# Triangular inverse of a DeltaNet block: levels 1 to 4 as four 32x32 diagonal tiles, level 5 as 32x32 corners

## The diff under test

Levels 1 to 4 are computed as four 32x32 diagonal tiles of a head and stored in 128 columns for each half (Tq, Uq, Xq, Mq, Bq), masks and identity block too. At level 4 the results are also written into Th (64x64 blocks of T) and U. Level 5 computes only the 32x32 corners: X and PU for both 64x64 blocks, PT for the upper one. Level 6 is as before, reading Th and writing Xh.

```diff
 # TensorE
             def blocks(name, lhsT, rhs, t):
                 open_bank(pe, name)
                 for h in range(HEADS):
-                    s = slice(HALF_P * h, HALF_P * h + HALF_P)
-                    for rows in halves():
-                        mm = pe.matmul(bank_of(name)[rows, s], lhsT[rows, t, s], rhs[rows, t, s], start=True, stop=True)
+                    s = slice(QUARTER * h, QUARTER * h + QUARTER)
+                    for rows in quarters():
+                        mm = pe.matmul(bank_of(name)[rows, s], lhsT[rows, t, s], rhs[rows, t, s], start=True, stop=True,
+                                       tile_position=(rows.start, rows.start))
                 ended(mm, name)
+            def corners(name, source, out, terms, n=2):
+                open_bank(pe, name)
+                for h in range(HEADS):
+                    for r in range(n):
+                        rows = quarters()[2 * r + out]
+                        lhsT, rhs = terms(h, quarters()[2 * r], quarters()[2 * r + 1], r)
+                        mm = pe.matmul(bank_of(name)[rows, QUARTER * h:QUARTER * h + QUARTER], lhsT, rhs, start=True, stop=True,
+                                       tile_position=(quarters()[2 * r + source].start, rows.start))
+                ended(mm, name)
...
+                    elif widen:
+                        corners(f"X{level}_{t}", 0, 1, lambda h, q0, q1, r: (in_full(Bm, q0, t, h, q1), by_quarter(Tq, q0, t, h)))
                     else:
                         pe.wait_ge(S["mask_ready"], TT * (level - 1) + t + 1)
-                        blocks(f"X{level}_{t}", Mb, Tb, t)
+                        blocks(f"X{level}_{t}", Mq, Tq, t)
...
+                    elif widen:
+                        corners(f"PT{level}_{t}", 1, 1, lambda h, q0, q1, r: (in_full(U, q1, t, h, q1), by_quarter(Xq, q1, t, h)), 1)
+                        corners(f"PU{level}_{t}", 1, 0, lambda h, q0, q1, r: (by_quarter(Xq, q1, t, h), in_full(U, q1, t, h, q1)))
                     else:
-                        blocks(f"PT{level}_{t}", Ub, Xb, t)
-                        blocks(f"PU{level}_{t}", Xb, Ub, t)
+                        blocks(f"PT{level}_{t}", Uq, Xq, t)
+                        blocks(f"PU{level}_{t}", Xq, Uq, t)
 # VectorE
-                        evacuated(v.tensor_tensor(Tb[:, t, :], Tb[:, t, :], bank_of(name)[:, 0:256], ALU.subtract), name)
+                        if level < LEVELS - 3:
+                            ins = v.tensor_tensor(Tq[:, t, :], Tq[:, t, :], bank_of(name)[:, 0:P], ALU.subtract)
+                        elif level == LEVELS - 3:
+                            v.wait_ge(S["U_zero"], 1)
+                            for rows in quarters()[:2]:
+                                v.tensor_tensor(by_head(Th[rows, t, :])[:, :, rows], by_head(Tq[rows, t, :]),
+                                                by_head(bank_of(name)[rows, 0:P]), ALU.subtract).then_inc(S["diag_read"], 1)
+                            v.wait_ge(S["diag_read"], 2 * t + 2)
+                            ins = v.tensor_tensor(Tq[:, t, :], Tq[:, t, :], bank_of(name)[:, 0:P], ALU.subtract)
+                        else:
+                            q0, q1 = quarters()[:2]
+                            ins = v.tensor_scalar(by_head(Th[q1, t, :])[:, :, q0], by_head(bank_of(name)[q1, 0:P]),
+                                                  -1.0, None, ALU.mult)
+                        evacuated(ins, name)
...
+                    elif level == LEVELS - 3:
+                        for rows in quarters():
+                            ins = v.tensor_tensor(by_head(U[rows, t, :])[:, :, rows], by_head(Uq[rows, t, :]),
+                                                  by_head(bank_of(name)[rows, 0:P]), ALU.subtract)
                     elif level == LEVELS - 2:
-                        for rows in halves():
...
+                        for r in range(2):
+                            q0, q1 = quarters()[2 * r:2 * r + 2]
+                            ins = v.tensor_scalar(by_head(U[q0, t, :])[:, :, q1], by_head(bank_of(name)[q0, 0:P]),
+                                                  -1.0, None, ALU.mult)
 # ScalarE
-                    rows = slice(0, P) if level < LEVELS - 1 else halves()[1]
-                    evacuated(a.activation(Xb[rows, t, :], bank_of(f"X{level}_{t}")[rows, 0:256], ACT.Copy), f"X{level}_{t}")
+                    x = bank_of(f"X{level}_{t}")
+                    if level < LEVELS - 2:
+                        ins = a.activation(Xq[:, t, :], x[:, 0:P], ACT.Copy)
+                    elif level == LEVELS - 2:
+                        for rows in quarters()[1::2]:
+                            ins = a.activation(Xq[rows, t, :], x[rows, 0:P], ACT.Copy)
+                    else:
+                        rows = halves()[1]
+                        ins = a.activation(Xh[rows, t, :], x[rows, 0:256], ACT.Copy)
+                    evacuated(ins, f"X{level}_{t}")
 # GpSimd
+            g.memset(Th[:, :, :], 0.0).then_inc(S["U_zero"], 1)
```

More of the change, by code:

```diff
@@ L53 @@
 HALF_P = P // 2
+QUARTER = P // 4
 C_IDENT = 0
@@ L70 @@
 C_LEVEL = C_FOLD + 32
-C_BLOCK = C_LEVEL + (LEVELS - 1) * HALF_P
-CONSTS = C_BLOCK + HALF_P
+C_BLOCK = C_LEVEL + (LEVELS - 2) * QUARTER
+CONSTS = C_BLOCK + QUARTER
 TIE = 2.0 ** -16
@@ L118, in constants @@
     a[:, C_STRICT:C_STRICT + P] = s < c
-    row, column = r[:, None] % HALF_P, r[None, :HALF_P]
-    for level in range(LEVELS - 1):
+    row, column = r[:, None] % QUARTER, r[None, :QUARTER]
+    for level in range(LEVELS - 2):
         b = 1 << level
-        a[:, C_LEVEL + level * HALF_P:C_LEVEL + (level + 1) * HALF_P] = (
+        a[:, C_LEVEL + level * QUARTER:C_LEVEL + (level + 1) * QUARTER] = (
             (row // (2 * b) == column // (2 * b)) & (row % (2 * b) < b) & (column % (2 * b) >= b))
-    a[:, C_BLOCK:C_BLOCK + HALF_P] = row == column
+    a[:, C_BLOCK:C_BLOCK + QUARTER] = row == column
     a[:, C_ONES:C_ONES + P] = 1
@@ L215, in level_mask, with quarters @@
         def level_mask(level):
-            return cst[:, C_LEVEL + level * HALF_P:C_LEVEL + (level + 1) * HALF_P].rearrange("p (a b) -> p a b", a=1)\
-                .to_broadcast([P, HEADS, HALF_P])
+            return cst[:, C_LEVEL + level * QUARTER:C_LEVEL + (level + 1) * QUARTER].rearrange("p (a b) -> p a b", a=1)\
+                .to_broadcast([P, HEADS, QUARTER])
         def halves():
             return [slice(0, HALF_P), slice(HALF_P, P)]
+        def quarters():
+            return [slice(QUARTER * q, QUARTER * q + QUARTER) for q in range(4)]
         def by_head(t):
@@ L244, in hybrid_block @@
         U = view(area, 0, (TT, 512))
-        Tb, Ub, Xb = view(area, 1024, (TT, 256)), view(area, 1536, (TT, 256)), view(area, 2048, (TT, 256))
+        Th, Xh = view(area, 1024, (TT, 256)), view(area, 2048, (TT, 256))
+        Tq, Uq, Xq = view(area, 1536, (TT, P)), view(area, 1792, (TT, P)), view(area, 2560, (TT, P))
         Bm, _, QKT, Dm = (view(area, 3072 + 1024 * n, (TT, 512)) for n in range(4))
-        Mb, Bb = view(area, 3072 + 1024, (TT, 256)), view(area, 2560, (TT, 256))
+        Mq, Bq = view(area, 3072 + 1024, (TT, P)), view(area, 2816, (TT, P))
         sq = view(area, 3072 + 1024, (TT, 512))
@@ L347, in hybrid_block @@
             router_in late_in b2_in b1_in bias_ready bias_picked lin_ready dve_chain act_chain pool_chain sqrt_x xn_ready sig_c cb_ready ba_read sp_in sp_exp g_ready gbc_ready
-            diff_ready decay_ready conv_sig qkv_ready z_sig ss_ready rs_sqrt kn_ready U0_ready mask_ready
+            diff_ready decay_ready conv_sig qkv_ready z_sig ss_ready rs_sqrt kn_ready U0_ready U_zero diag_read mask_ready
             r_ready o_sq oss_ready o_sqrt yb_arg yb_sig yb_done lru_exp lru_m lru_sqrt lru_b lru_out
@@ L718, in _ @@
                 for h in range(HEADS):
-                    s = slice(HALF_P * h, HALF_P * h + HALF_P)
-                    for rows in halves():
-                        mm = pe.matmul(bank_of(name)[rows, s], Ub[rows, t, s], ident[rows, rows], start=True, stop=True)
+                    s = slice(QUARTER * h, QUARTER * h + QUARTER)
+                    for rows in quarters():
+                        mm = pe.matmul(bank_of(name)[rows, s], Uq[rows, t, s], ident[rows, rows], start=True, stop=True,
+                                       tile_position=(rows.start, rows.start))
                 ended(mm, name)
@@ L727, in blocks, with by_quarter, in_full @@
                 for h in range(HEADS):
-                    s = slice(HALF_P * h, HALF_P * h + HALF_P)
-                    for rows in halves():
-                        mm = pe.matmul(bank_of(name)[rows, s], lhsT[rows, t, s], rhs[rows, t, s], start=True, stop=True)
+                    s = slice(QUARTER * h, QUARTER * h + QUARTER)
+                    for rows in quarters():
+                        mm = pe.matmul(bank_of(name)[rows, s], lhsT[rows, t, s], rhs[rows, t, s], start=True, stop=True,
```

(57 more changed lines are left out.)

## What the kernel has to compute

```python
a_mat = jnp.where(strict, jnp.einsum('bhncd,bhnsd->bhncs', kb, k) * decay, 0.0)
eye = jnp.eye(c, dtype=q.dtype)
t_mat = lax.linalg.triangular_solve(eye + a_mat, jnp.broadcast_to(eye, a_mat.shape),
                                    left_side=True, lower=True, unit_diagonal=True)
u = jnp.matmul(t_mat, v * beta[..., None])
w = jnp.matmul(t_mat, kb * jnp.exp(gc)[..., None])
...
def step(state, inp):
    v_new = u_c - jnp.einsum('bhcd,bhde->bhce', w_c, state)
    ...
```

## Where the time went without the edit

| | |
|---|---|
| median of 3 runs | 1247.62 us (1246.46 to 1248.63) |
| profiled execution, own time | 1246.63 us |
| its span | 1244.5 us |
| mean granted TensorE clock | 0.994 |
| TensorE matmul busy | 1174.9 us, 94% |
| VectorE, ScalarE, GpSimd busy | 526.1, 164.9, 297.6 us |
| DMA | 465.11 MB, mean 374 GB/s |
| chain that ended last | TensorE 51%, DMA 39%, GpSimd 5% |

### Its profile

The page is one execution under the profiler, slowest core; times in us unless marked ns, Lnnn a source line. Parts: engine busy times, 40 slices in busy tenths (PEclk is TensorE's granted clock), DMA queues, the critical chain, the costliest instruction groups (busy, mean ns, idle before and its releaser), DMA issues.

```text
span 1244.5 us, 17023 instructions
## 1 busy us (share of the span) xinstructions
PE 1174.9 (94%) x6095; PEld 538.1 (43%) x6095; DVE 526.1 (42%) x923; ACT 164.9 (13%) x316; POOL 297.6 (24%) x164
## 2 busy tenths in 40 slices
PE   5999999999999999999999999999899999999996
PEld 1888888845333333333333333333333333333332
DVE  0584774345544343423352354434223444442224
ACT  1212521112110010000100010000000011000002
POOL 0001560000422222222332222222222422222220
PEclk9999999999999999999999999999999999999999
DMA  9943578888899999999898999999999899999995
GB/s 348 306 152 135 182 279 301 232 320 352 341 430 429 429 428 428 429 427 429 367 430 372 428 429 429 430 428 428 428 429 377 371 430 428 428 429 427 429 429 228
DMA packets 63835, 465.11 MB, mean 374 GB/s; under 512 B 7521, under 2 KB 32322, under 8 KB 36034
## 3 DMA queue, kind: packets, MB, share of 16 engines
q1 hardware_dynamic: 58592, 460.24, 90.1%
q10 hardware_dynamic: 5090, 4.26, 1.7%
q0 software_dynamic: 128, 0.26, 0.1%
HBM read 461.86 MB, written 1.05 MB: 372 GB/s over the span
## 4 chain that ended last, share of the span: by engine, by line
PE 51%; DMA 39%; POOL 5%; ACTq 1%; issue 1%; ACT 1%; SPq 1%; DVE 1%; POOLq 0%; DVEq 0%
DMA ring<-in_w 38%; PE bank L962 16%; PE bank L578 11%; PE bank L1055 9%; POOL ring L2010 5%; PE bank L800 2%; PE bank L831 2%; PE bank L919 2%; PE bank L1027 2%; PE bank L730 1%; DMA ring<-in_w_ada 1%; PE bank L926 1%; PE bank L600 1%; PE bank L557 1%; PE bank L598 0%
## 5 line engine op out<-in xcount | busy, mean ns | idle before, releaser
L962 PE MATMUL bank<-ring,gatesT 128*64 128x512 f32 x2176 | 483.7, 599 | 38.4 <-POOL ring L2010 38.3
L2010 POOL COPY ring<-ring 128x2048 f32 x132 | 251.4, 1933 | 765.8 <-DMA ring<-in_w 602.4
L962 PEld LDWEIGHTS bank<-ring,gatesT 128*64 128x64 f32 x2176 | 158.5, 138 | 356.6 <-issue 328.8
L1055 PE MATMUL bank<-ring,gatesT 128*64 128x512 f32 x1088 | 241.4, 595 | 0.8 <-POOLq L1996 0.8
L1593 DVE TENSOR_TENSOR ybT<-bank,modreg 128x512 f32<-128x512 f32 x68 | 43.8, 686 | 349.4 <-PE bank L962 349.4
L578 PE MATMUL bank<-hT,ring 128*128 128x256 f32 x640 | 141.4, 380 | 0.0
L1055 PEld LDWEIGHTS bank<-ring,gatesT 128*64 128x64 f32 x1088 | 74.8, 137 | 143.8 <-issue 135.2
L578 PEld LDWEIGHTS bank<-hT,ring 128*128 128x128 f32 x640 | 120.4, 190 | 17.3 <-issue 1.2
L1585 DVE TENSOR_TENSOR x_sb<-x_sb,bank 128x512 f32<-128x512 f32 x136 | 84.2, 681 | 43.6 <-PE bank L1027 43.5
L1900 ACT ACTIVATE gatesT<-gatesT 128x512 f32<-128x512 f32 x34 | 21.4, 631 | 593.9 <-DVE gatesT L1597 593.9
L1610 DVE TENSOR_TENSOR gatesT<-bank,modreg 128x512 f32<-128x512 f32 x34 | 23.5, 692 | 167.2 <-PE bank L1055 167.2
(11 more groups left out here) (318 smaller groups left out, 730.6 us busy)
## 6 DMA issues: line engine op xcount, KB each, us to landing
ring<-in_w SPq DMA_DIRECT2D x191, 2048.0 KB, 21.1
ring<-in_w_ada SPq DMA_DIRECT2D x24, 1024.0 KB, 9.4
ring<-in_w_in SPq DMA_DIRECT2D x20, 1024.0 KB, 5.2
ring<-in_w_out SPq DMA_DIRECT2D x4, 1024.0 KB, 10.1
ring<-in_w_branch_gdn SPq DMA_DIRECT2D x4, 512.0 KB, 5.8
ring<-in_w_branch_lru SPq DMA_DIRECT2D x4, 512.0 KB, 6.8
ring<-in_w SPq DMA_DIRECT2D x2, 1024.0 KB, 7.3
ring<-modreg ACTq DMA_DIRECT2D x24, 64.0 KB, 5.7
```

Of the source, the lines that this page charges most:

```text
L962: mm = pe.matmul(bank[bU[half]][64 * group:64 * group + 64, :], hsel[:, k % 4, C64 * (k // 4):C64 * (k // 4) + C64], w[:, at:at + 512], st ...
L1055: mm = pe.matmul(bank[b][64 * group:64 * group + 64, :], actT[:, k % 4, 64 * (k // 4):64 * (k // 4) + 64], w[:, kk, 512 * group:512 * grou ...
L2010: ins = g.tensor_copy(weights(2 * n, 2)[:, s], ring_pairs[:, ds(src, 1), s].rearrange("p a n -> p (a n)"))
```

## A guess before measuring

TensorE's time and ScalarE's copy of X were taken to bound 150 to 206 us; 3.5 us for levels 1 to 4, about 0.5 for level 5 and some 0.3 for T made 4.2 us less: 1243.4 us, range 1240.5 to 1247.3.

## Measured

Change in run time: +0.46%.

| | before | after |
|---|---|---|
| median | 1247.85 us (1246.46 to 1249.90, 11 runs) | 1253.76 us (1250.62 to 1257.54, 11 runs) |
| profiled execution, own time | 1246.63 us | 1257.35 us |
| its span | 1244.5 us | 1255.3 us |
| end of the projection ahead of T | 150.34 us | 151.28 us |
| start of level 6 | 203.91 us | 211.05 us |

The ratio is 1.0046, 95% interval 1.0035 to 1.0058: the change costs 5.9 us of median. The profiled execution lies near the upper end of its runs, so its 10.8 us of span are not the typical loss; its 6.2 us in T and levels 1 to 5 are close to it.

A forecast was written before the change was run, and what follows sets the result against it.

The forecast's parts named there:

- TensorE sets the order here and that only its time and ScalarE's copy of X matter: Around 150 to 206 us: the chain runs through TensorE without a stop; ScalarE's half-width copy saves some 0.1 us a level.
- 32x32 tiles take 10.2 ns an instruction: Levels 1 to 4: rate taken from the shift product, making PT and PU 1.31 us a level, 0.77 less.
- T and levels 1 to 5 would be 4.2 us shorter: Levels 1 to 4 save 3.5 us, level 5 about 0.5, the product for T some 0.3.
- VectorE's and GpSimd's part hides behind the projection: Each level: the 7.10 us projection hides VectorE's smaller operations at levels 4 and 5 and GpSimd's extra memset.
- the end would move by the whole amount: Kernel end: expert weights load as TensorE frees the ring, so the whole 4.2 us should reach the end.
- The way to a slower kernel that the prediction named: Levels 1 to 4: 32x32 instructions still take 33 ns, 12.5 us in all, 1259 us; slower overall had 0.12.
- its limit near 17 ns an instruction: Levels 1 to 4: an issue limit would leave only level 5's gain, 1246.5 us; no chance of its own given.
- the prediction's own term: Level 5: 32 and 48 instructions, fewer tiles side by side, four copies instead of two, about 0.5 us less.
- every rival: 32x32 tiles at 33 ns (1259 us) or an issue limit near 17 ns (1246.5 us); slower overall 0.12.

## Afterwards

### Why the prediction was wrong

The main cause of the slower kernel is that TensorE ran out of instructions. Its instructions arrive by DMA in blocks of 256, one block ahead. In the changed kernel T and level 1 use up a block in 1.36 us, and the next one was usable 6.16 us after that block had been entered (153.04 to 159.20), as its packet waited for 3.8 us beside 418 GB/s of weights. TensorE stood for 4.42 us, and for 0.92 and 0.64 us at levels 3 and 4. The stop was followed by a stretch at half the clock that made one projection 2.95 us longer, and another behind level 5 was 1.69 us longer, for a reason that stays open. Together 10.6 us, against 4.4 us that the small tiles save in the same trace: the 6.2 us by which T and levels 1 to 5 got longer. With the same instructions in an order that puts parts of the projection between the products the kernel took 1245.25 us, 0.29% below the kernel before, with no stop in levels 1 to 4 and the clock full.

Point by point:

- That TensorE sets the order here and that only its time and ScalarE's copy of X matter: the first half held, the second was the step that failed. It left out what feeds TensorE. The row was there to read: 18 packets of the instruction queue in the page before, 16 KB each, in the trace spaced some 10 us apart through the inverse, one for each level and its projection. The change brings 448 weight loads and matmuls a level, and 512 of them in 3.2 us at T and level 1.
- That 32x32 tiles take 10.2 ns an instruction, from a product of four tiles of 32 columns elsewhere in the kernel: right. 64 took 0.64 us of weight loads in the changed kernel. The Trainium skill (TensorEngine Tiling (Array Packing), Key Properties) has different tiles load weights and multiply in parallel; the trace agrees: 64x64 tiles took 67 ns an instruction one at a time and 33 ns two side by side.
- That T and levels 1 to 5 would be 4.2 us shorter: right in size once the stops are gone, 4.4 us in the changed kernel without its stops and its slow projections, 4.67 us with the projection spread. With only level 5 in the new form that level took 2.42 us against 3.16, 0.74 us less, where 0.5 was expected.
- That VectorE's and GpSimd's part hides behind the projection: right. In T and levels 1 to 5 of the changed kernel TensorE waited for nothing but instructions (6.0 us) and ScalarE (1.4 us).
- That the end would move by the whole amount: nearly. With the projection spread the medians are 3.6 us apart, of 4.67 us in the trace.
- The way to a slower kernel that the prediction named, tiles that do not overlap four deep and 1259 us, is not what happened; nor is its limit near 17 ns an instruction, which would have left level 5 (0.5 us by the prediction's own term, so 1247.1 us and not its 1246.5). There is a limit, but on a whole block of 256 instructions and not on each: PT and PU of level 2, 128 instructions in 1.35 us or under 11 ns each, ran through without a stop.
- The range of 1240.5 to 1247.3 us did not hold 1253.76. The 12% for slower were too few, because every rival was a rate of the array.

With each 64x64 product split into two of 32 columns, so that the kernel before had as many instructions but no 32x32 tile, the stop and the half clock appeared too, at the same instruction (1.66 us, and a projection of 10.17 us); it took 1264.84 us. With the weight loads of the changed kernel held back by some 2 us the stop was 1.89 us and the time 1251.56 us, beside 1248.87 of the kernel before. So the burst makes the stop, and the weights ahead of the packet make it long.

What stays open: why the clock fell behind level 5 of the changed kernel. With level 5 alone in the new form it did not, nor with the projection spread, nor with the weight loads held back (7.10 us for the projection there), so it is not the corners alone; whether a stop ahead of it brought it about was not isolated. The kernel before was not run with its own projection spread, so a part of the 3.6 us may be the order's and not the tiles'. In the profiled execution another 3.7 us were lost behind level 6 (7.1 us late at its start, 10.8 at the end). The clock explains some (granted 0.96 between 260 and 300 us, where before had 1.00), and the rest was not followed.

### What to carry to other kernels

Smaller tiles buy array time with instructions. Before cutting matmuls up, count TensorE's instructions (weight loads, matmuls and semaphore instructions) in blocks of 256 and compare the time that a block takes with what the next one needed here from the start of that block, 2.3 to 3.6 us and some 6 us beside a full stream of weights. Where long matmuls follow the short ones anyway, put some of them between: the same instructions gained 3.6 us instead of losing 5.9. Idle gaps put down to "issue" that lie a multiple of 256 instructions apart, each with a packet of the instruction queue that ends 1.2 to 1.6 us before the gap does, are the mark to look for.

### What the runs showed of the hardware

- At the stops a TensorE block of 256 instructions became usable 1.2 to 1.6 us after its 16 KB packet ended; a packet took 0.9 to 1.5 us, and started 3.8 us after the block ahead of it was entered while weights moved at 418 GB/s, 1.05 us after with none moving, and 0.05 us after in the best case.
- The granted clock was at half behind stops of 1.20, 1.66, 1.89 and 4.42 us; behind those of 0.64 and 0.92 us at levels 3 and 4 the next projection took its usual 7.12 us.
- Two 64x64 tiles side by side took 33 ns an instruction with 64 moving columns and 30 ns with 32; two 32x32 tiles took 18 ns with 32 columns (0.58 us of weight loads for 32) and four took 10 ns. So the size of the tile and the number side by side set the rate, and the moving columns hardly did.
